# Gathers of v's rows issued only once the third last one has landed

**Trace summary.** The page is one execution under the profiler, slowest core; times in us unless marked ns, Lnnn a source line. Parts: engine busy times, 40 slices in busy tenths (PEclk is TensorE's granted clock), DMA queues, the critical chain, the costliest instruction groups (busy, mean ns, idle before and its releaser), DMA issues.

```text
span 768.2 us, 7065 instructions; the slowest of 8 cores (762.2 to 768.2 us)
## 1 busy us (share of the span) xinstructions
PE 532.2 (69%) x3067; PEld 242.3 (32%) x3067; DVE 187.7 (24%) x355; ACT 66.3 (9%) x110; POOL 106.4 (14%) x103
## 2 busy tenths in 40 slices
PE   1999987888997798777756566766655170077765
PEld 1557544455685442222100101101023070071000
DVE  5127000003120010000000001003857998720001
ACT  2234200000020020010000000001020000010000
POOL 0000300000000000000000000000051478845300
PEclk9968878777898998899555655656576555557555
DMA  8999999999999999999999999999999999999992
GB/s 257 341 340 338 340 341 340 337 346 344 340 340 334 344 335 342 343 336 340 344 330 344 343 338 341 337 334 343 340 340 328 343 339 343 340 337 328 346 338 88
DMA packets 35954, 254.27 MB, mean 331 GB/s; under 512 B 4584, under 2 KB 4712, under 8 KB 5098
## 3 DMA queue, kind: packets, MB, share of 16 engines
q1 hardware_dynamic: 26452, 189.68, 72.6%
q0 software_dynamic: 9472, 64.15, 24.6%
HBM read 257.92 MB, written 0.26 MB: 336 GB/s over the span
## 4 chain that ended last, share of the span: by engine, by line
DMA 55%; PE 28%; DVE 11%; issue 2%; ACT 2%; POOL 2%; DVEq 0%; POOLq 0%; ACTq 0%
PE psum L467 28%; DMA weight_ring<-w_in 21%; DMA x_normed<-peer_v,expert_index_once 7%; DMA weight_ring<-w_out 7%; DMA weight_ring<-peer_u,expert_index 6%; DMA weight_ring<-peer_wq 4%; DMA weight_ring<-w_proj_a 3%; DMA weight_ring<-w_ple_gate 3%; DMA weight_ring<-w_proj_b 3%; DVE weight_ring L1497 2%; POOL weight_ring L440 1%; DMA x_normed<-x_in 1%; DVE norm_stats L1112 1%; DVE h_features L1424 1%; DVE decays L1454 1%
## 5 line engine op out<-in xcount | busy, mean ns | idle before, releaser
L467 PE MATMUL psum<-h_features,weight_ring 128*128 128x160 f32 (+2 forms) x576 | 125.3, 398 | 18.3 <-DMA weight_ring<-w_in 18.2
L467 PEld LDWEIGHTS psum<-h_features,weight_ring 128*128 128x128 f32 (+1 forms) x576 | 105.1, 214 | 46.7 <-DMA weight_ring<-w_in 26.7
L467 PE MATMUL psum<-weight_ring,transposed_a 128*32 128x512 f32 x384 | 80.8, 936 | 45.8 <-DMA weight_ring<-w_ple_gate 20.6
L467 PE MATMUL psum<-weight_ring,h_features 128*32 128x512 f32 (+1 forms) x640 | 72.7, 580 | 6.3 <-DMA weight_ring<-w_in 6.3
L467 PE MATMUL psum<-decay_logs,decays 128*128 128x32 f32 (+2 forms) x160 | 30.5, 382 | 64.7 <-DVE decay_logs L1489 47.2
L1497 DVE SCALAR_TENSOR_TENSOR weight_ring<-weight_ring,x_normed 128x2048 f32<-128x2048 f32 x24 | 54.5, 2290 | 11.1 <-DMA weight_ring<-peer_u,expert_index 11.1
L467 PEld LDWEIGHTS psum<-decay_logs,decays 128*128 128x128 f32 (+1 forms) x160 | 30.0, 291 | 68.1 <-issue 49.0
L440 POOL DMA_INDIRECT x_normed<-peer_u,expert_index x4 | 6.7, 1683 | 321.4 <-DVE expert_index L1369 320.4
L467 PE MATMUL psum<-weight_ring,decay_logs 128*32 128x256 f32 (+1 forms) x192 | 46.6, 517 | 6.5 <-DMA weight_ring<-w_in 6.5
L440 POOL DMA_INDIRECT weight_ring<-peer_u,expert_index x24 | 41.0, 1706 | 33.2 <-DVE weight_ring L1497 26.2
L467 PE MATMUL psum<-weight_ring,expert_weight_sel 128*32 128x512 f32 x168 | 35.2, 950 | 14.8 <-DMA weight_ring<-peer_v,expert_index_once 13.7
(11 more groups left out here) (253 smaller groups left out, 384.0 us busy)
## 6 DMA issues: line engine op xcount, KB each, us to landing
weight_ring<-w_in SPq DMA_DIRECT2D x104, 1024.0 KB, 22.7
weight_ring<-w_proj_b SPq DMA_DIRECT2D x16, 1024.0 KB, 24.8
weight_ring<-w_out SPq DMA_DIRECT2D x16, 1024.0 KB, 25.9
weight_ring<-peer_wq SPq DMA_DIRECT2D x16, 1024.0 KB, 26.2
weight_ring<-w_ple_gate SPq DMA_DIRECT2D x16, 1024.0 KB, 26.0
weight_ring<-w_proj_a SPq DMA_DIRECT2D x8, 1024.0 KB, 26.8
x_normed<-x_in SPq DMA_DIRECT2D x2, 1024.0 KB, 8.3
weight_ring<-w_ple SPq DMA_DIRECT2D x2, 1024.0 KB, 38.2
```

Source lines behind the costliest of these rows:

```text
L467: return pe.matmul(dst, lhs, rhs, start=start, stop=stop, skip_group_check=True)
```

**Timings so far.**

| what | before |
|---|---|
| median of 3 runs | 768.88 us (768.78 to 769.74) |
| span of the profiled execution, slowest core (core 2) | 768.2 us |
| spans of the 8 cores | 762.2 to 768.2 us |
| PE busy | 532.2 us (69%) |
| VectorE busy | 187.7 us (24%) |
| GpSimd busy | 106.4 us (14%) |
| HBM read | 257.92 MB, 336 GB/s with the writes over the span |
| issues of v's gathers, first and last | 654.2 and 728.8 us |
| v's gathers, issue to landing, min / median / max | 16.7 / 24.6 / 33.7 us |

**Task.**

```python
def peer(x, w_q, sub_keys, u, v):          # u, v: 16384 x 2048
    ...                                    # expert: 128 indices for each token
    def block(args):
        xt, et, gt = args
        hid = jnp.einsum('td,ted->te', xt, u[et])
        w = gt * jax.nn.gelu(hid, approximate=False)
        return jnp.einsum('te,ted->td', w, v[et])
    ...
h = layer_norm(DEEPNORM_ALPHA * h + y_c + ple, ln_b_g[i], ln_b_b[i])
```

**Modification.** The issue of a gather of v's rows gets one more wait. From the eleventh of them on (`g >= 10`, `n = 32 + g`), GpSimd first waits until gather `n - 3` has landed. The waits for the places stay as they were.

```diff
+CLOSE_FROM, CLOSE = 10, 3
...
                     pool.wait_ge(hidden_done, SLOTS - V_RING + g + 1)
                 else:
                     pool.wait_ge(rows_used, g - V_RING + 1)
+                if g >= CLOSE_FROM:
+
+                    before = n - CLOSE
+                    pool.wait_ge(gathered[rows_place(before)], 16 * rows_count(before))
                 pool.indirect_dma_start(
                     out=rows_slot(n), out_offset=None, in_=peer_v,
```

**After the run.** Change in run time: +0.55%.

With the change the kernel takes 773.98 us (median of 6 runs, 773.49 to 775.63), against 769.40 us of the kernel before on the same chip (median of 6 runs). The ratio is 1.0055, 95% interval 1.0042 to 1.0068: it is slower by some 4.2 us (0.55% of 769.4; the two medians lie 4.6 us apart). The spans of the eight cores in the profiled execution are 766.5 to 773.8 us (762.2 to 768.2 before).

A forecast was written before the change was run, and what follows sets the result against it. Where the change acts, the kernel was taken to be bound by its DMA engines, always busy at 338 GB/s. The sum was 768.9 - 1 (slow engine's gain) + 0.5 (stalls) = 768.4 us, between 763 and 772.

The forecast's parts named there:

- The eleventh gather will be issued at about 697 us in place of 678.6: GpSimd's issue of v's rows: the eleventh gather waits until about 697 us, all later ones follow at 2.65 us each.
- the slowest DMA engine still has 5.3 us of work in its queue: DMA queue when gather n-3 has landed: two gathers left, so rows arriving within some 3 us keep the slowest engine running.
- The rival that was named: Turn from landing to first packets over 5.3 us: 0.15 us lost for each of 22 gathers, 772 us; chance of slower 0.26.
- Holding the leading engines back costs nothing: DMA engines during the waits: the slowest sets the last landing, 760.4 us; a mean engine is done near 753.7.
- An engine gains hardly 2% when others stop: Last slice of 19.2 us: 21.5 GB/s for each engine against 21.1 under full load, about 1 us over the 60 left.
- The -1 us: Term for the slow engine's gain of hardly 2% in bandwidth when others stop, about 1 us over the 60 us left.
- the +0.5 us: Term for small stalls from uneven gathers, 0.5 us in the sum; the text said they may take as much as the gain.

**Why the prediction was wrong.**

The main cause of the 0.55%: when each gather waits for the landing of the third one before it (a distance of three), the queue of the DMA engines holds too little work. The same wait with a distance of four measured a ratio of 1.0001 (0.9989 to 1.0013), with six 0.9995, with two 1.0219. From the thirteenth gather of v's rows to the last, a gather lands every 2.85 us (mean of the cores) where it was 2.72, and the data rate, a mean of the cores too, is 325 GB/s from 720 to 740 us where it was 339. A smaller part is the first wait, which empties the engines once. The distance sets two things at once, how much work is queued and how far the 16 engines can drift apart; with a distance of two a mean engine stood empty for 3.1 of the 18 us from 722 to 740 us, but with three for only 0.2 us, and there the two were not told apart.

- **The eleventh gather will be issued at about 697 us in place of 678.6: right.** It was 696.6 us.

- **When the third last gather has landed, the slowest DMA engine still has 5.3 us of work in its queue, so if new rows reach the engines within some 3 us it never stops, and the last landing stays at 760.4 us: this step failed.** On core 2 the last landing was at 764.8 us. The time to the new rows was not far off: 0.8 us from the landing to the issue, and 1.7 to 2.8 us from the start of the issue to the first packet (1.7 on core 3, 2.8 on core 2, at the eleventh gather), 2.5 to 3.6 us in all. But the step asked only whether the slowest engine runs dry, and took what is left of the 5.3 us as a reserve. The wait ends with the last of the 16 parts of a gather, and by then the other engines are further on. At the first wait the leading ones were some 7 us ahead, and from 695 to 699 us one engine of 16 was at work on core 2. In the turns behind it they were up to 1.8 us ahead, as much as is left of 5.3 us after 3.6.

  The same can be reckoned by whole turns, as an estimate. With a distance of two, where latency alone sets the pace, a gather landed 7.0 us behind the landing that released it on the slowest core (0.8 us to the issue and 6.2 us to the landing; 6.8 us as a mean of the cores). Three gathers are 3 x 2.7 = 8.1 us of DMA work. That leaves 1.1 us, less than the 1.8 us over which the parts land. Four gathers are 10.8 us of work and leave 3.8 us, more than the 2.8 us measured there, and the loss is gone. Two are 5.4 us, less than a turn, and it was 3.4 us for each gather. The estimate fits all the distances that were run. The trace doesn't show how it comes about with three: the engines were hardly ever empty from 722 to 740 us (0.2 us of 18, as before), and what got longer were the packets.

- **The rival that was named, landing, wake, issue and start of the packets together over 5.3 us, "at 0.15 us lost for each of 22 gathers" 772 us: nearly the right size, by a condition that was not met.** The loss was 0.13 us for each gather from the thirteenth on, but the way from landing to first packet took 2.5 to 3.6 us. Its 772 us also lacked the first stop.

- **Holding the leading engines back costs nothing, since the slowest one sets the end: half wrong.** While GpSimd waited for the eighth gather to land, the leading engines ran out of work: a mean engine stood empty for 3.8 us. With the wait at the eleventh gather alone, and a deep queue behind it, the kernel was slower by 0.22% (0.09 to 0.34%), 1.7 us. But with a distance of four, 2.6 us of such empty time cost nothing measurable. How much of the 4.2 us is the empty stretch is therefore known only to lie between nothing and some 1.7 us (2.6 at the end of the interval). Part of it comes back, as the last engine is closer to the mean one at the end: 4.4 us behind before, 1.7 us with that wait alone, 0.7 us with the change.

- **"An engine gains hardly 2% when others stop": wrong.** The drain was read as a mean over a slice in which the full load was still on for a part. In a stretch with one engine at work it moved 27 GB/s, and in the drain of the kernel before 25; under full load it is 21. Evening the engines out still gained nothing: with a distance of four the last engine was 1.4 us behind the mean one, and the ratio was 1. The mean engine had become 3.2 us slower there, 2.6 us of them empty at the first wait. What the leading engines move ahead of time is work that need not be done later. The Trainium skill, DMA: Bandwidth & Descriptors, section Specifications, gives about 27 GiB/s for one engine and about 358 GB/s from HBM for one core. The trace agrees in kind: 16 times what one engine does alone would be far over 358 GB/s, and the 16 together stay at 339. One engine alone moves 26.5 GB/s here, less than 27 GiB/s, which are 29.0 GB/s; the measurement decides.

- **The sum, 768.9 - 1 + 0.5 = 768.4 us.** The -1 us was what the slowest engine gains when the others are held back, the +0.5 us was for stalls; the stalls were the term that was far too small. Measured in landings, the last gather came 3.3 us later, and the end of the kernel adds some 0.6 us, in which a lower granted clock at the end was seen on core 2 but not tested.

- **Rival explanations.** That the loss is the first stop alone is refuted: with the wait at the eleventh gather alone the stop is the same, and the ratio was 1.0022 (1.0009 to 1.0034) against 1.0055 (1.0042 to 1.0068). That engines disturb one another when they run level is refuted only as far as 3 us: with that one wait the parts of a gather land over 3.2 us and the rate is 341 GB/s as a mean of the cores, with a distance of four 2.8 us and 339. Whether 1.8 us is too close is open. With a wait at the eleventh and one at the twenty-second gather, and a deep queue, the parts landed over 1.5 to 2.7 us behind the second wait and the rate was 333 GB/s; this speaks for some cost of level engines or of their common start.

- **What stays open:** why an engine that is nearly always busy moves less when the queue is short (0.98 busy at 323 GB/s on core 2). From 700 us to the last landing a packet of 8 KB takes 0.398 us as a mean where it took 0.381, and more of them take over 1 us (1.6% against 0.5%). After the first emptying the first packets are slow, 0.53 to 0.77 us at 699.5 us on core 2; that such starts make up all of it was not tested.

**What to carry to other kernels.**

A wait that ties an issue to a landing makes a loop: landing, wake, issue, first packet, landing. Count it whole, here 7.0 us, and give the queue that much work plus the time over which the parts of one gather land; here three gathers were too few and four were enough, and more than four brought nothing. Ask of each wait what the leading engines have left when it ends, and not only the slowest one.
In this kernel a deep queue cost nothing: what a leading engine moves ahead has to be moved anyway, and what it doesn't move while it is held back is left for the end. The distance between the mean engine and the last one at the end was no gain to be had, as evening the engines out took empty time.
To see how a rate changes with load, take a stretch with constant load, not a slice across the change.

**What the runs showed of the hardware.**

- The DMA engines of one core drift apart by 9 us within the first five gathers of u's rows and stay some 8 us apart: the parts of one gather of v's rows landed over 8.4 us in the kernel before (mean of the cores), on core 2 over 11 us and more, with the last one or two engines well behind the rest (for the last gather the median part at 753.1, the second last at 756.7, the last at 760.4 us). The Trainium skill, DMA: Bandwidth & Descriptors, section Latency and other measured facts, says that two of the engines are usually slower than the others and holds the descriptor rings of GpSimd's queue for the likeliest reason. The numbers of the engines can't be read from these traces, so it is neither borne out nor refuted.
- From the start of the issue of an indirect gather to its first packet on an empty engine it was 1.7 to 2.8 us. The Trainium skill, DMA: Bandwidth & Descriptors, section Specifications, gives about 1 us to the first byte on GpSimd's path; here the measurement decides.
- A packet of 8 KB took 0.309 us, 26.5 GB/s, each time when its engine worked alone (22 packets from 755 us on, core 2, before). With all 16 at work the median was 0.309 us too and the mean 0.381 us (core 2, 700 to 740 us): the load shows as some longer packets, not as a slower pace of each.
